# Input projection of a decoder trunk: four output tiles side by side, k outermost

### What does this kernel compute?

```
def rmsnorm(x, g):
    y = x32 * lax.rsqrt(jnp.mean(x32 * x32, axis=-1, keepdims=True) + EPS)
    return y * g

def conv_pool_mixer(xn, w_in, ...):        # xn = rmsnorm(x, even_norm)
    proj = xn @ w_in                       # (512, 1024) @ (1024, 2048)
    h, gate_b, gate_c, pin = jnp.split(proj, ...)
    ya = gate_b * causal_dwconv3(gate_c * h, conv_w)
    ...
```

### What was edited?

The first four units are projected together: for k = 0 to 5 each of the four banks gets its three products of that k, in three passes over the banks (`wh*xh`, then `wh*xl`, then `wl*xh`); k = 6 and 7 follow bank by bank (`first_end`). To feed that, a ring slot holds at first not one unit but two k of all four (k = 2u and 2u+1 in slot u). The loads of x are one k each instead of two; those of the weights are half a slot each for the first two slots (four pieces of 128x128 from four units), a slot each for the last two. Squares and their sums are interleaved with the roundings and remainders of x. The statistics stand behind the first bank's end, the bias matmuls behind the second's, the spread behind the third's, with the fourth's end (six matmuls) behind it. VectorE rounds the very first weight piece, and GpSimd takes three half-slot remainders instead of two. The warming matmuls are four of 256 columns instead of three of 512.

```diff
--- before.py
+++ after.py
@@ -99,7 +99,7 @@
 
 PACK = [(3, 0, 512), (2, 512, 384), (0, 896, 128), (1, 1024, 256)]
 MAGIC = float(0x5F3759DF)
-WARM = 3
+WARM = 4
 
 
 def relative_bucket(dist):
@@ -214,16 +214,17 @@
         s_par = sem("s_par")
         s_par_b = sem("s_par_b")
         s_warm = sem("s_warm")
-        s_xin = [sem(f"s_xin{n}") for n in range(4)]
+        s_xin = [sem(f"s_xin{n}") for n in range(KT)]
         s_pool = sem("s_pool")
         s_setup = sem("s_setup")
         s_bvmm = sem("s_bvmm")
         s_bv = sem("s_bv")
         s_rows = sem("s_rows")
         s_raw = [sem(f"s_raw{s}") for s in range(RING)]
-        s_raw_a = sem("s_raw_a")
-        s_hi_a = sem("s_hi_a")
-        s_lo_a = sem("s_lo_a")
+        s_raw_a = [sem("s_raw_a0"), sem("s_raw_a1")]
+        s_hi_a = [sem("s_hi_a0"), sem("s_hi_a1")]
+        s_lo_a = [sem("s_lo_a0"), sem("s_lo_a1")]
+        s_first = sem("s_first")
         s_hi = sem("s_hi")
         s_lo = sem("s_lo")
         s_unit = sem("s_unit")
@@ -306,6 +307,10 @@
 
         ident = par[:, C_IDENT:C_IDENT + P]
 
+        def chunk(buf, kk):
+
+            return buf[:].rearrange("p (j k n) -> p j k n", j=4, k=2)[:, :, kk, :]
+
         def half(h):
 
             return slice(h * HEAD, (h + 1) * HEAD)
@@ -345,26 +350,39 @@
 
                 return w[bass.ds(i, 1)].rearrange("a p n -> (a p) n")
 
-            def x_load(n):
-                sp.dma_start(x[:, 2 * n:2 * n + 2, :], xt[:, 2 * n:2 * n + 2, :]).then_inc(s_xin[n], 16)
-
+            def x_load(k):
+                sp.dma_start(x[:, k, :], xt[:, k, :]).then_inc(s_xin[k], 16)
+
+            def first_rows(k0, k1):
+
+                return w_in[0:4, :, k0 * P:k1 * P].rearrange("j p n -> p j n")
+
+            def half_load(u, kk, done):
+                sp.dma_start(chunk(raw[u], kk), first_rows(2 * u + kk, 2 * u + kk + 1)).then_inc(done, 16)
+
+            def pair_load(u):
+                dst = raw[u][:].rearrange("p (j n) -> p j n", j=4)
+                sp.dma_start(dst, first_rows(2 * u, 2 * u + 2)).then_inc(s_raw[u], 16)
 
             sp.dma_start(par[:, 0:C_FFN], params[:, 0:C_FFN]).then_inc(s_par, 16)
-            x_load(0)
-            sp.dma_start(raw[0][:, 0:SLOT // 2], w_in[0, :, 0:SLOT // 2]).then_inc(s_raw_a, 16)
-            load(0, 0, raw[0][:, SLOT // 2:], w_in[0, :, SLOT // 2:], True)
-            x_load(1)
-            load(1, 1, raw[1][:], w_in[1], True)
-            x_load(2)
-            x_load(3)
-            load(2, 2, raw[2][:], w_in[2], True)
+            for u in range(2):
+                x_load(2 * u)
+                half_load(u, 0, s_raw_a[u])
+                x_load(2 * u + 1)
+                half_load(u, 1, s_raw[u])
+            x_load(4)
+            pair_load(2)
+            x_load(5)
             sp.dma_start(par[:, C_FFN:], params[:, C_FFN:]).then_inc(s_par_b, 16)
-            load(3, 3, raw[3][:], w_in[3], True)
+            x_load(6)
+            x_load(7)
+            pair_load(3)
             for dst, src in ((oh_sb[0:BUCKETS, :], onehot), (cnt_sb[0:2 * PAIRS, :], count),
                              (rel_sb[0:BUCKETS, :], rel)):
                 sp.dma_start(dst, src).then_inc(s_setup, 16)
             sp.dma_start(poolraw, poolw).then_inc(s_pool, 16)
-            sp.wait_ge(s_lo_a, 2)
+            for u in range(2):
+                sp.wait_ge(s_lo_a[u], 1)
             with sp.Fori(1, GROUPS) as i:
                 for s in range(RING):
                     load(U_IN + i * 4 + s, s, raw[s][:], pick(w_in, i * 4 + s))
@@ -405,11 +423,16 @@
                 pool.wait_ge(s_hi, u + 1)
                 nc.gpsimd.tensor_tensor(wl[s][:], raw[s][:], plain(wh[s][:]), ALU.subtract).then_inc(s_lo, 1)
 
-            for s in range(2):
-                pool.wait_ge(s_hi, s + 1)
-                second = slice(SLOT // 2, SLOT)
-                nc.gpsimd.tensor_tensor(wl[s][:, second], raw[s][:, second], plain(wh[s][:, second]),
-                                        ALU.subtract).then_inc(s_lo, 1)
+            def rest_first(u, kk):
+                return nc.gpsimd.tensor_tensor(chunk(wl[u], kk), chunk(raw[u], kk), plain(chunk(wh[u], kk)),
+                                               ALU.subtract)
+
+            pool.wait_ge(s_hi, 1)
+            rest_first(0, 1).then_inc(s_lo, 1)
+            pool.wait_ge(s_hi_a[1], 1)
+            rest_first(1, 0).then_inc(s_lo_a[1], 1)
+            pool.wait_ge(s_hi, 2)
+            rest_first(1, 1).then_inc(s_lo, 1)
             for s in range(2, RING):
                 rest(s, s)
             with pool.Fori(1, UNITS // RING) as i:
@@ -432,7 +455,7 @@
 
             def round_first(k):
 
-                act.wait_ge(s_xin[k // 2], 16)
+                act.wait_ge(s_xin[k], 16)
                 nc.scalar.activation(xh[:, k, :], x[:, k, :], ACT.Copy, scale=col(C_GAIN + k)).then_inc(s_xh, 1)
 
             def square_first(k):
@@ -455,23 +478,31 @@
 
             act.wait_ge(s_small, 1)
             nc.scalar.activation(spare[:], gate[:], ACT.Copy)
+            def round_chunk(u, kk):
+                return nc.scalar.activation(chunk(wh[u], kk), chunk(raw[u], kk), ACT.Copy)
+
             act.wait_ge(s_par, 16)
             round_first(0)
-            act.wait_ge(s_raw_a, 16)
-            nc.scalar.activation(wh[0][:, 0:SLOT // 2], raw[0][:, 0:SLOT // 2], ACT.Copy).then_inc(s_hi_a, 1)
             round_first(1)
             act.wait_ge(s_raw[0], 16)
-            nc.scalar.activation(wh[0][:, SLOT // 2:], raw[0][:, SLOT // 2:], ACT.Copy).then_inc(s_hi, 1)
+            round_chunk(0, 1).then_inc(s_hi, 1)
+            square_first(0)
             round_first(2)
+            act.wait_ge(s_raw_a[1], 16)
+            round_chunk(1, 0).then_inc(s_hi_a[1], 1)
+            square_first(1)
             round_first(3)
-            round_unit(0, 1, True)
-            for k in range(4, KT):
+            act.wait_ge(s_raw[1], 16)
+            round_chunk(1, 1).then_inc(s_hi, 1)
+            square_first(2)
+            round_first(4)
+            round_unit(0, 2, True)
+            square_first(3)
+            for k in range(5, KT):
                 round_first(k)
-            round_unit(0, 2, True)
-            for k in range(KT):
-                square_first(k)
-                if k == 3:
-                    round_unit(0, 3, True)
+                square_first(k - 1)
+            square_first(KT - 1)
+            round_unit(0, 3, True)
             act.wait_ge(s_par_b, 16)
             act.wait_ge(s_pool, 16)
             nc.scalar.activation(bh[:, POOLW, :], poolraw, ACT.Copy).then_inc(s_pwh, 1)
@@ -726,26 +757,22 @@
                 rsqrt(TB, lambda t, y: nc.vector.scalar_tensor_tensor(
                     small[:, 3, 0:TB], t, 1.5, y, ALU.add, ALU.mult).then_inc(s_rn, 1))
 
-            def rest_half(u):
-                first = slice(0, SLOT // 2)
-                nc.vector.tensor_tensor(wl[u][:, first], raw[u][:, first], plain(wh[u][:, first]),
-                                        ALU.subtract).then_inc(s_lo_a, 1)
-
             link(nc.vector.memset(gate[:], 0.0))
             clear_acc()
             dve.wait_ge(s_par, 16)
             link(nc.vector.tensor_scalar(gqs[:], col(C_QK), HEAD ** -0.5, None, ALU.mult))
+            dve.wait_ge(s_raw_a[0], 16)
+            nc.vector.tensor_copy(chunk(wh[0], 0), chunk(raw[0], 0)).then_inc(s_hi_a[0], 1)
             rest_x(0, 0)
-            dve.wait_ge(s_hi_a, 1)
-            rest_half(0)
-            for k in range(1, 4):
+            dve.wait_ge(s_hi_a[0], 1)
+            nc.vector.tensor_tensor(chunk(wl[0], 0), chunk(raw[0], 0), plain(chunk(wh[0], 0)),
+                                    ALU.subtract).then_inc(s_lo_a[0], 1)
+            rest_x(0, 1)
+            dve.wait_ge(s_warm, 1)
+            for k in range(2, KT):
                 rest_x(0, k)
-            dve.wait_ge(s_hi, 2)
-            rest_half(1)
-            for k in range(4, KT):
-                rest_x(0, k)
-            dve.wait_ge(s_warm, 1)
-            for k in range(KT):
+                add_squares(0, k - 2, sq_first[(k - 2) % len(sq_first)])
+            for k in range(KT - 2, KT):
                 add_squares(0, k, sq_first[k % len(sq_first)])
             norm_rsqrt(0)
 
@@ -768,7 +795,10 @@
             dve.wait_ge(s_rstd, 1)
             for g in range(GROUPS):
                 def scaled(dst, j):
-                    dve.wait_ge(s_unit, U_IN + 4 * g + j + 1)
+                    if g == 0 and j < 3:
+                        dve.wait_ge(s_first, j + 1)
+                    else:
+                        dve.wait_ge(s_unit, U_IN + 4 * g + j + 1)
                     return nc.vector.tensor_tensor(dst, bank[j][:], rstd[:], ALU.mult)
 
                 scaled(hs, 0).then_inc(s_inev, 1)
@@ -1061,43 +1091,57 @@
 
             pe.wait_ge(s_acc, 1)
             for n in range(WARM):
-                last = mm(obank[:], acc[:, 0:P], acc[:], start=True, stop=True)
```

(61 more changed lines are left out.)

### What does the profiler show before the change?

How to read it: one execution, slowest core, us unless ns; L and a number is a source line. 1 busy time by engine, 2 the same in 40 slices (tenths; PEclk the granted TensorE clock), 3 DMA queues, 4 the chain that set the end, 5 groups by cost and what they waited for, 6 DMA issues and landing times.

```text
span 1179.6 us, 16023 instructions
## 1 busy us (share of the span) xinstructions
PE 1166.3 (99%) x5222; PEld 951.9 (81%) x5222; DVE 591.2 (50%) x1042; ACT 511.4 (43%) x750; POOL 521.3 (44%) x220
## 2 busy tenths in 40 slices
PE   8999999999999999999999999998999999999998
PEld 5788888888888888887777877776888888888887
DVE  6875754454455322236676767657544544551000
ACT  5333444444444433335566655534544444443221
POOL 2544534444444666643333322224444444447663
PEclk9999999999999999998999989899999999999999
DMA  6222322223222233332221212213232232223332
GB/s 238 91 107 89 107 90 98 88 99 107 89 89 80 85 98 98 102 98 72 72 72 53 71 53 89 81 36 108 89 104 89 92 107 89 84 74 98 98 98 82
DMA packets 35900, 108.11 MB, mean 92 GB/s; under 512 B 4192, under 2 KB 4192, under 8 KB 35872
## 3 DMA queue, kind: packets, MB, share of 16 engines
q1 hardware_dynamic: 33536, 103.49, 26.6%
q10 hardware_dynamic: 2336, 4.24, 1.2%
HBM read 105.57 MB, written 2.15 MB: 91 GB/s over the span
## 4 chain that ended last, share of the span: by engine, by line
PE 96%; DVE 2%; DMA 1%; ACT 1%; issue 1%; SPq 0%; DVEq 0%; ACTq 0%
PE bank L1018 20%; PE bank L1019 20%; PE bank L1020 20%; PE spt L1018 8%; PE spt L1019 8%; PE spt L1020 8%; PE obank L1223 2%; PE spt L1195 2%; PE spt L1194 2%; PE spt L1205 2%; PE bank L1271 1%; DVE acc L719 1%; PE bank L1300 1%; DMA x<-xt 1%; PE bank L1291 0%
## 5 line engine op out<-in xcount | busy, mean ns | idle before, releaser
L406 POOL TENSOR_TENSOR wl<-raw,wh 128x1024 fp32r<-128x1024 f32 x214 | 518.0, 2425 | 634.1 <-ACT wh L427 633.8
L1018 PE MATMUL bank<-xh,wh 128*128 128x512 f32 x1024 | 406.8, 397 | 1.9 <-DVE wl L731 1.9
L1020 PE MATMUL bank<-xh,wl 128*128 128x512 f32 x1024 | 401.2, 392 | 0.0
L1019 PE MATMUL bank<-xl,wh 128*128 128x512 f32 x1024 | 400.9, 391 | 0.0
L427 ACT ACTIVATE wh<-raw 128x1024 fp32r<-128x1024 f32 x215 | 224.7, 1050 | 129.1 <-PE spt L1020 124.6
L1018 PEld LDWEIGHTS bank<-xh,wh 128*128 128x128 f32 x1024 | 194.1, 190 | 42.8 <-DVE wl L731 2.7
L1020 PEld LDWEIGHTS bank<-xh,wl 128*128 128x128 f32 x1024 | 193.5, 189 | 40.8
L1019 PEld LDWEIGHTS bank<-xl,wh 128*128 128x128 f32 x1024 | 194.3, 190 | 38.3
L844 DVE TENSOR_TENSOR work<-bank,rstd 128x512 f32<-128x512 f32 x88 | 60.7, 691 | 238.3 <-PE bank L1020 238.3
L1018 PE MATMUL spt<-bh,wh 128*128 128x512 f32 x448 | 175.2, 391 | 4.5 <-DVE x L815 4.1
L1020 PE MATMUL spt<-bh,wl 128*128 128x512 f32 x448 | 175.0, 391 | 0.0
(11 more groups left out here) (131 smaller groups left out, 911.3 us busy)
## 6 DMA issues: line engine op xcount, KB each, us to landing
raw<-w_up SPq DMA_DIRECT2D x88, 512.0 KB, 3.2
raw<-w_down SPq DMA_DIRECT2D x32, 384.0 KB, 3.1
raw<-w_down SPq DMA_DIRECT2D x32, 320.0 KB, 2.8
raw<-w_qkv SPq DMA_DIRECT2D x16, 512.0 KB, 3.4
raw<-w_in SPq DMA_DIRECT2D x15, 512.0 KB, 3.3
raw<-w_out SPq DMA_DIRECT2D x8, 512.0 KB, 3.2
raw<-w_qkv SPq DMA_DIRECT2D x16, 256.0 KB, 2.6
work<-bias_rows ACTq DMA_DIRECT2D x16, 256.0 KB, 3.3
```

The source lines that it names most:

```text
L406: nc.gpsimd.tensor_tensor(wl[s][:], raw[s][:], plain(wh[s][:]), ALU.subtract).then_inc(s_lo, 1)
L1018: mm(dst, wh[s][:, w], hi, start=first, stop=False)
L1019: mm(dst, wh[s][:, w], lo, start=False, stop=False)
L1020: return mm(dst, wl[s][:, w], hi, start=False, stop=last)
```

### How long did it take before?

| what | value |
|---|---|
| time, median | 1181.5 us |
| span of the profiled execution | 1179.6 us |
| TensorE (PE) matmul busy | 1166.3 us, 99% of the span |
| VectorE (DVE), ScalarE (ACT), GpSimd (POOL) busy | 50%, 43%, 44% |
| chain that ended last: PE share | 96% |
| PE busy in 6 to 8 / 20 to 25 / 25 to 30 us | 0.30 / 4.55 / 4.00 us |
| PE busy in 30 to 35 / 35 to 40 us | 5.00 / 5.00 us |
| granted PE clock in 8 to 10 / 10 to 12 us (1.00 is full) | 0.70 / 0.50 |
| DMA share in 8 to 20 us | 0.97 to 1.05 |
| POOL remainder of one unit (L406), mean of 214 | 2.425 us |
| two bias matmuls (L1094, L1095), start to next product | 29.13 to 30.52 us |

### What was predicted before the run?

TensorE's matmuls were taken as the bound. Start 6.2, 90 matmuls 20.4, clock 1.5, statistics 1.0, wait 0.5, bias about 1.4, spread 0.6, chain 4.1 gave 35.7 against 36.73 us: 1.0 less, 1180.5 us, range 1178.0 to 1182.8.

### Did it help?

About level: a run takes 0.19% less time than it did.

The changed kernel took 1181.55 us as the median of 22 executions (1176.95 to 1182.66), the kernel before 1182.94 us of 22 (1178.30 to 1186.11). The ratio is 0.9981 with a 95% interval of 0.9972 to 0.9989: 0.19% less, about 2.2 us (the two medians differ by 1.4 us). The forecast of 1180.5 us had been made from a median of three executions, 1181.5 us.

A forecast was written before the change was run, and what follows sets the result against it.

The forecast's parts named there:

- from there everything runs as before: After unit 4's first product, forecast at 35.7 us against 36.73, nothing changes, so the 1.0 us gain stays to the end.
- The start: First product on TensorE at 6.2 us instead of 8.17, about 2.0 us earlier, through a halved x transfer.
- The low clock at the start: Between 8.17 and 24.16 us, 1.9 us went to low granted clock and a wait for x; 1.5 us kept.
- The wait of the statistics: TensorE's 1.45 us wait for the sum of squares would be nearly gone, with 0.5 us left.
- The chain behind the spread: Spread's end to unit 4's first product: 4.1 us, covered by only six matmuls (1.36 us), so 2.7 us new idle time.
- The rival, narrow weight pieces that land slowly: Slow pieces and late unit 3 delay statistics and spread, uncovered chain on top: 1184 us; over 0.5% slower given 0.03.

### Why was the prediction right, and where not?

The forecast was 1.0 us less than before, 1180.5 us; measured were about 2.2 us less (ratio 0.9981), at 1181.55 us. The direction, the smallness and the main reason for it held. Two terms of the sum and its last step, "from there everything runs as before", did not, and their errors partly cancelled; that the total came near is in part luck. In what follows, the remainder is the part that rounding takes off a weight tile, unit 4 is the first unit projected behind the four side by side, and unit 5 the next.

**Main cause.** What the change wins is time for TensorE at the front; what sets the end of this stretch is another chain, which moved much less. Unit 4 can't start until the sum of squares (VectorE) has given the statistics, the inverse root, the spread, rstd (ScalarE), the rounding of unit 4 behind it and its remainder (GpSimd). The sum ended at 24.96 us instead of 25.85, where the first product came 2.2 us earlier. Unit 4 started 1.6 us earlier (35.15 instead of 36.73): 0.8 by the statistics, 0.7 because 12 matmuls instead of 15 stand between statistics and spread. TensorE had done 78 product matmuls by the statistics instead of 63, so 18 were left to cover the rest of the chain instead of 33, and six instead of 18 behind the spread. The outcome was a new wait of 2.66 us, and 1.6 us of low clock behind it. In the kernel before, moving the spread back so that six matmuls followed, and nothing else, made the same wait and took 1186.1 instead of 1182.7 us (unit 5 4.37 us later than in a trace that began alike). In the changed kernel, moving the spread ahead so that twelve followed brought unit 5 forward by 3.3 us; it took 1178.7 us, with a ratio of 0.9967 to before against 0.9981, and intervals that touch.

**The start, forecast at 6.2 us.** It came at 5.97: right. That this was worth 2.0 us was the sum's silent assumption, and it doesn't hold in general: in a second trace of the kernel before, the first matmuls ran at full clock, and the statistics still began at 26.02, where they had begun at 26.00 with low clock at the start. What TensorE had gained became a longer wait for the sum (2.26 instead of 1.45 us). In the changed kernel the statistics stand behind two paths that end within 0.3 us of each other, the sum of squares (24.96) and the six matmuls that wait for unit 3's remainder (25.2); both hang on VectorE's sums, so starting the matmuls earlier moves neither by itself.

**The low clock at the start, kept at 1.5 us.** In the three traces of the changed kernel it was not there: TensorE waited 0.65 to 0.94 us after the warming matmuls, instead of 1.87 in the first trace of before, and its products ran 0.23 us apart from the first pass on. The Trainium skill, page "TensorE: Matmul & The Clock Gate", Part 1, names 1.2 and 2.4 GHz as the two levels of the clock gate; the traces agree, with granted clocks of 0.50 and 1.00 and matmuls 0.43 and 0.23 us apart.

**The wait of the statistics, kept at 0.5 us.** The wait was there, but at another place and larger: 1.18 us (1.42 and 1.39 in the two other traces) for the remainder of unit 3, ahead of the first bank's end; then the statistics found the sum ready. The prediction had named the reason (unit 3 is rounded after the last square) and undersized it. The squares wait for VectorE's sums, and a sum takes 0.68 us when nothing holds it up but up to 2.9 us while GpSimd takes a remainder. Rounding unit 4 ahead of the store of rstd made this worse: three sums took 6.28 us instead of 4.26, and the statistics started 2.7 us later (0.8 of them because the sums began later). By the Trainium skill, page "SBUF — State Buffer", section "SBUF: two separate sides", a VectorE operation with two SBUF inputs and a GpSimd operation that reads SBUF hold their shared ports in turn, each for a whole instruction. The trace agrees: GpSimd's remainder ran from 20.55 to 23.62, 0.73 us longer than the 2.34 of unit 4, and one sum ran inside it from 20.70 to 21.38; the next sum, begun at 21.49, ended only at 24.17, 0.55 us after the remainder.

**The chain behind the spread, forecast at 4.1 us with 2.7 us of new idle time.** Measured 4.05 and 2.66: right, and the part that made the forecast small.

**"From there everything runs as before."** This was the step that failed. Behind the wait the clock fell, and unit 4's 24 matmuls took 7.20 us instead of 5.58. With ten useless matmuls in the wait they took 5.57, and the kernel took 1179.2 us against 1180.9 on the same chip. Sum for the traces: 35.15 instead of the forecast 35.7, then 1.6 us lost, and unit 5 at 42.35. Against the first trace of before (42.31) that is no gain, where 1.0 had been forecast. Against the second (43.91) it is 1.6 us: there the clock had fallen behind the longer wait for the sum, and unit 4 started at 38.34 instead of 36.73.

**The rival, narrow weight pieces that land slowly.** It was real but rare: in two of seven traces with the new loads ScalarE waited over 1 us for the second piece. In one of these, with six warming matmuls, unit 3's remainder ended at 24.52 instead of 23.62 and unit 4 started 0.87 us later.

**What stays open.** The size of the gain. Over the executions whose clock was kept (those of before that several comparisons share counted once), 38 of the changed kernel have a mean of 1180.4 us, 66 of the kernel before 1182.8. In the traces, unit 5 starts at 42.31 and 43.91 us before and at 42.35, 42.39 and 42.59 after. From there to the end the times are 1137.2 to 1137.3 us in both kernels, but for one trace of the changed kernel, 1134.0, which had less low clock in its attention part (540 to 820 us: 0.95 against 0.93). So in the traces the difference lies in two places: a stretch of low clock behind the statistics, which the kernel before has in some executions (1.6 us), and the attention part, which the change doesn't touch and which differs between executions of one kernel. How often each occurs, two and three traces can't tell. The mean granted clock is 0.9837 against 0.9824, and 1 of 38 executions lies at 0.981 or below against 14 of 66. The low stretch in unit 4, 7.20 us at 0.76, lowers the clock of a whole execution by 0.24 x 7.20 / 1180 = 0.0015 and costs 1.6 us, so by this estimate the difference in clock, 0.0013, accounts for some 1.4 of the 2.4 us between the means. Each of the five traces has one low stretch in its first 43 us, so that difference would lie in the attention part or in executions that were not traced.

### What carries over to other kernels?

Before making an engine start earlier, find what the next fixed point of the stretch waits for: here a sum on VectorE, and what TensorE gained ahead of it became a wait (in the kernel before, 0.8 us of full clock at the start made the wait for the sum 0.8 us longer). When work is pulled ahead of a latency chain, count what is left to stand behind the chain's last link (here six matmuls, 1.4 us, for 4.1 us), and move the link forward with it. A wait can have a second price, the slower clock behind it (1.6 us here); short, useful work kept for such a place could be worth more than its own time (ten useless matmuls there went with a median 1.7 us lower; useful ones were not tried). And compare more than one trace of each kernel: by the first pair the change had won nothing at unit 5, by the second trace of the kernel before 1.6 us.

### What did the runs show of the hardware?

- A wait does not always bring the clock down. Behind 2.66 us it fell in four traces and held in one; it fell behind 1.87 and 1.92 us (the kernel before, and with its spread moved back) and behind 2.26 us, and in no trace did a full clock fall behind the waits of 0.65 to 1.49 us.
- Where a low stretch lies decides what it costs. At 8 to 12 us, with a wait for the sum behind it, it cost the kernel before nothing (statistics at 26.00 with it, 26.02 without); at 27 to 30 us it moved unit 5 by 1.6 us.
- The warming matmuls don't leave TensorE at full speed in each execution. With four of 256 columns, one trace in six started its products at half speed: the first twelve matmuls took 5.14 us instead of 2.85, while the granted clock of that stretch read 1.00. There the spacing of the matmuls (0.43 us and more) told more than the clock column.
- The same load landed about 1 us later in some executions: the rounding of the second weight piece began between 7.29 and 7.78 us in five traces, and at 8.38 and 8.45 us in two, where ScalarE waited over 1 us for it. The loads are the same in all seven.
